# Moving a token mixer's preparation from a block of its own into the mixer's block

**Profile.** One profiled execution on the slowest core, in us unless ns is written; L12 is line 12 of the kernel. 1 busy time (PEld: TensorE's weight loads), 2 busy tenths in 40 slices (PEclk: granted clock), 3 DMA queues, 4 the chain that ended last, 5 costly groups with the idle time before them and its releaser, 6 DMA issues. The chain is left out here.

```text
span 5206.1 us, 69803 instructions
## 1 busy us (share of the span) xinstructions
PE 4239.2 (81%) x26052; PEld 3569.9 (69%) x26052; DVE 2523.2 (48%) x5187; ACT 1947.1 (37%) x3342; POOL 378.8 (7%) x579
## 2 busy tenths in 40 slices
PE   7768849999977378656754478799999998999999
PEld 7667838888866145433431247699999998878787
DVE  4889825777755456788615623332222222122233
ACT  3667732333332367577644333221111111011143
POOL 1111140000000011000020000000000000000000
PEclk9889968999988579777887689899999999999999
DMA  5342340000000311000032116522121123534221
GB/s 189 104 137 67 95 71 13 17 14 14 10 9 6 88 44 37 13 3 4 5 116 86 66 67 206 160 55 50 49 50 47 36 50 101 173 131 141 91 74 58
DMA packets 339287, 357.09 MB, mean 69 GB/s; under 512 B 146651, under 2 KB 288777, under 8 KB 332681
## 3 DMA queue, kind: packets, MB, share of 16 engines
q1 hardware_dynamic: 292665, 180.43, 12.8%
q0 software_dynamic: 46416, 173.92, 9.9%
HBM read 233.22 MB, written 122.19 MB: 68 GB/s over the span
## 5 line engine op out<-in xcount | busy, mean ns | idle before, releaser
L1097 PE MATMUL fu_ps<-fu_h_hi,fu_w_lo 128*128 128x424 f32 (+1 forms) x1760 | 624.6, 355 | 34.2 <-DVE fu_h_lo L1155 31.4
L1098 PE MATMUL fu_ps<-fu_h_lo,fu_w_hi 128*128 128x424 f32 (+1 forms) x1760 | 623.6, 354 | 0.0
L1099 PE MATMUL fu_ps<-fu_h_hi,fu_w_hi 128*128 128x424 f32 (+1 forms) x1760 | 623.6, 354 | 0.0
L1338 PE MATMUL fd_ps<-fd_w_lo,fd_a_hi 128*128 128x512 f32 (+1 forms) x1088 | 427.8, 393 | 23.1 <-DVE fd_w_lo L1469 19.0
L1339 PE MATMUL fd_ps<-fd_w_hi,fd_a_lo 128*128 128x512 f32 (+1 forms) x1088 | 425.8, 391 | 0.0
L1340 PE MATMUL fd_ps<-fd_w_hi,fd_a_hi 128*128 128x512 f32 (+1 forms) x1088 | 425.6, 391 | 0.0
L1097 PEld LDWEIGHTS fu_ps<-fu_h_hi,fu_w_lo 128*128 128x128 f32 x1760 | 332.6, 189 | 41.4 <-issue 35.8
L1098 PEld LDWEIGHTS fu_ps<-fu_h_lo,fu_w_hi 128*128 128x128 f32 x1760 | 332.7, 189 | 5.7
L1099 PEld LDWEIGHTS fu_ps<-fu_h_hi,fu_w_hi 128*128 128x128 f32 x1760 | 332.6, 189 | 5.7
L1128 ACT ACTIVATE fu_gpre<-fu_ps 128x424 f32<-128x424 f32 (+1 forms) x110 | 56.2, 514 | 680.2 <-PE fu_ps L1099 680.2
L3018 PE MATMUL ap_ps<-ident,ap_lg 128*128 128x128 f32 x1088 | 195.8, 329 | 114.4 <-ACT ap_lg L3097 73.7
(11 more groups left out here) (595 smaller groups left out, 9125.2 us busy)
## 6 DMA issues: line engine op xcount, KB each, us to landing
fd_x<-x SPq DMA_DIRECT2D x48, 512.0 KB, 4.7
aT<-fu_gate POOLq DMA_DIRECT2D x22, 1056.0 KB, 7.8
fu_w_raw<-in_ffn_up SPq DMA_DIRECT2D x44, 512.0 KB, 5.4
fd_a<-aT SPq DMA_DIRECT2D x32, 704.0 KB, 4.8
x<-fd_x POOLq DMA_DIRECT2D x32, 512.0 KB, 3.0
fd_w_raw<-in_ffn_down SPq DMA_DIRECT2D x10, 1024.0 KB, 12.1
zT<-pi_zc POOLq DMA_DIRECT2D x44, 212.0 KB, 2.2
za<-pi_za POOLq DMA_DIRECT2D x16, 546.0 KB, 3.1
```

Of the source, the lines that this page charges most:

```text
L1097: pe.matmul(out, wl, hh, start=(k == 0), stop=False)
L1098: pe.matmul(out, wh, hl, start=False, stop=False)
L1099: mm = pe.matmul(out, wh, hh, start=False, stop=(k == KD - 1))
L1338: pe.matmul(out, a_hi[:, s, k, 0:n], w_lo[:, k, cols], start=first, stop=False)
```

**Timings so far.**

| what | value |
|---|---|
| median of 3 runs | 5214.45 us (5211.48 to 5216.57) |
| the profiled execution's own time | 5207.9 us |
| its span in the trace | 5206.1 us |
| PE busy, share of the span | 4239.2 us, 81% |
| DVE busy | 2523.2 us, 48% |
| ACT busy | 1947.1 us, 37% |
| POOL busy | 378.8 us, 7% |
| granted PE clock, mean | 0.899 of full speed |

**Reference program.**

```python
def rwkv7_mix(z_rw, shift0, wkv0, W, i):
    z_prev = concatenate([shift0[:, None], z_rw[:, :-1]], axis=1)
    zs = z_rw + (z_prev - z_rw) * W['mu_shift'][i]
    r, k, v, xw, xa, xg = split_cols(zs, RWKV_SPLITS)
    ...                                   # decays, gates, key norms
    S_T, y = lax.scan(_wkv7_step, wkv0, seq)
    ...
    return out, S_T, z_rw[:, -1]          # z_rw[:, -1] is the shift state

def conformer_conv_mix(z_glu, conv0, W, i):
    u = z_glu[..., :C_CONV] * jax.nn.sigmoid(z_glu[..., C_CONV:])
    u_pad = concatenate([conv0, u], axis=1)
    c = causal_dwconv(u_pad, W['conv_w'][i], W['conv_b'][i])   # 31 taps a channel
    c = layernorm(c, W['conv_ln_g'][i], W['conv_ln_b'][i], CONV_LN_EPS)
    return silu(c), u_pad[:, -(CONV_W - 1):]                   # second: the conv state
```

**Modification.** The setup block goes, and its work stands in the mixer's block. SP asks for the first tile's rows, then for the mixer's parameters, then for the convolution's; it no longer waits for any store. POOL makes the masks, then does the gating products (formerly on DVE) and the diagonal matrices, now with one operation for each 128 channels instead of 31, and issues the state stores, awaited at the end of the block. PE, ACT and DVE wait for all the mixer's parameters (`par`) and masks (`const`) before the first tile. ACT's sigmoids of `z` and the turned-in convolution state come after the first `front`; PE does the first prompt tile without taps between its steps and does its 62 taps at the end, when the matrices are ready; then the new convolution states are turned out. The taps of the samples stand between the steps of the first sample tile.

```diff
-        setup = nc.Block()
-        with ExitStack() as conv_ctx, setup:
-            conv = conv_inputs(nc, ident, t, cv, pb[0:2], conv_ctx)
...
-                sp.wait_ge(par, 16 * (len(loads) + H))
-                sp.wait_ge(shift_st, 16 * 8)
-                conv["sync_last"](sp)
...
-                    for j in range(CONV_W):
-                        pool.tensor_scalar(cv["diag"][:, b, j, :], ident, cv["w"][:, b, j:j + 1], None, ALU.mult)
+        conv = conv_inputs(nc, ident, t, cv, pb[0:2], ctx)
+        N_PAR, N_CONST = 14, 38
         block = ctx.enter_context(nc.Block())
 
         @block.sync
...
             load(0)
+                for dst, src in loads:
+                    sp.dma_start(dst, src).then_inc(par, 16)
...
+            conv["sync"](sp)
             sp.wait_ge(*main["vec"].at("zs", 0))
             load(P)
...
         @block.gpsimd
         def _(pool):
...
+            conv["gpsimd"](pool)
+                pool.dma_start(t["shift_p"]...).then_inc(shift_st, 16)
+                for b in range(7):
+                    pool.dma_start(t["shift_s"]...).then_inc(shift_st, 16)
+            conv["gpsimd_store"](pool)
             pool.wait_ge(wkv_made, 1)
...
             pool.wait_ge(wkv_st, 32)
+            pool.wait_ge(shift_st, 16 * 8)
+            conv["gpsimd_stored"](pool)
...
         @block.tensor
...
-            for b in range(CONV_B):
-                for j in range(CONV_W):
-                    mm = pe.matmul(bank(4)[...], cv["diag"][:, b, j, :], cv["us"][:, b, :, j:j + DEC_SEQ], ...)
-            mm.then_inc(conv_made, 1)
-            pe.wait_ge(conv_taken, 1)
+            pe.wait_ge(par, 16 * N_PAR)
+            pe.wait_ge(const, N_CONST)
             keys_and_lora(main, 0)
             decays(main, 0)
-            body(main, 0, False, True)
+            conv["tensor_in"](pe)
+            body(main, 0, False, True, "late")
+            conv["tensor_out"](pe)
             with pe.Fori(1, TILES - 1) as i:
                 body(main, i, True, True)
...
-            body(samp, 0, False, True)
+            body(samp, 0, False, True, "sample")
...
         @block.scalar
...
             front(main, 0)
-            body(main, 0, False, True)
+            conv["scalar_in"](act)
+            body(main, 0, False, True, True)
+            conv["scalar_out"](act)
...
             body(samp, 0, False, True)
+            act.wait_ge(conv_made, 1)
+            for b in range(CONV_B):
+                act.activation(cv["c"][:, b, SEQ:NT], bank(4)[...], ACT.Identity, bias=cv["par"][:, 0, b:b + 1])
...
     def gpsimd(pool):
+        pool.memset(up[:, :, 0:PAD], 0.0).then_inc(*pool_s.step("pad"))
+        for b in range(CB):
+            pool.wait_ge(*act_s.at(f"sig{b}", 0))
+            pool.tensor_tensor(us[:, b, :, PAD:], z[:, b, SEQ:NT]..., z[:, CB + b, SEQ:NT]..., ALU.mult)
+            pool.tensor_tensor(up[:, b, PAD:], z[:, b, 0:SEQ], z[:, CB + b, 0:SEQ], ALU.mult).then_inc(*pool_s.step(f"u{b}"))
+        pool.wait_ge(par_ld, 16 * 5)
+        for b in range(CB):
+            pool.tensor_tensor(cv["diag"][:, b, :, :], ident.unsqueeze(1).to_broadcast([P, CW, P]), w[:, b, :].unsqueeze(2).to_broadcast([P, CW, P]), ALU.mult).then_inc(*pool_s.step(f"diag{b}"))
...
+    def ready(pe):
+        pe.wait_ge(*pool_s.at(f"diag{CB - 1}", 0))
```

More of the change, by code:

```diff
@@ L1658, in rwkv @@
             s.ahead = 0
-        conv_made, conv_taken = [ctx.enter_context(nc.semaphore("rw_" + x)) for x in ("sample_conv_made", "sample_conv_taken")]
-        setup = nc.Block()
-        with ExitStack() as conv_ctx, setup:
-            conv = conv_inputs(nc, ident, t, cv, pb[0:2], conv_ctx)
[L1665 to L1687, removed]
-                sp.wait_ge(par, 16 * (len(loads) + H))
-                sp.wait_ge(shift_st, 16 * 8)
-                conv["sync_last"](sp)
[L1692 to L1737, removed]
-                for b in range(CONV_B):
-                    for j in range(CONV_W):
-                        pool.tensor_scalar(cv["diag"][:, b, j, :], ident, cv["w"][:, b, j:j + 1], None, ALU.mult)
@@ L1742, in rwkv @@
+        conv_made = ctx.enter_context(nc.semaphore("rw_sample_conv_made"))
+        conv = conv_inputs(nc, ident, t, cv, pb[0:2], ctx)
+        N_PAR, N_CONST = 14, 38
         block = ctx.enter_context(nc.Block())
@@ L1753, in _ @@
             load(0)
+            with nc.allow_non_contiguous_dma(reason="parameters by channel"):
+                loads = ((mu[:, :], t["mu_shift"].rearrange("(b p) -> p b", p=P)), (w0[:, :], t["w0"].partition_broadcast(P)),
+                         (chp[:, 0, :], t["a0"].rearrange("(b p) -> p b", p=P)), (chp[:, 1, :], t["k_k"].rearrange("(b p) -> p b", p=P)),
+                         (chp[:, 2, :], t["k_a"].rearrange("(b p) -> p b", p=P)), (lora[0:32, :], t["w_lora"]), (lora[32:64, :], t["a_lora"]),
+                         (lora[64:128, :], t["g_lora"]), (ln_g[:, :], t["lnx_g"].partition_broadcast(P)), (ln_b[:, :], t["lnx_b"].partition_broadcast(P)))
+                for dst, src in loads:
+                    sp.dma_start(dst, src).then_inc(par, 16)
+                sp.wait_ge(const, 1)
+                for h in range(H):
+                    sp.dma_start(rk_w[64 * (h % 2):64 * (h % 2) + 64, h // 2, h:h + 1], t["r_k"][h, :].unsqueeze(1)).then_inc(par, 16)
+            conv["sync"](sp)
             sp.wait_ge(*main["vec"].at("zs", 0))
@@ L1780, in _, with own, select, same_block @@
         def _(pool):
+            n = 0
+            def own(op):
+                nonlocal n
+                n += 1
+                op.then_inc(const, 1)
+                pool.wait_ge(const, n)
+            def select(m, pattern, base, mult, op=ALU.is_ge):
+                own(pool.affine_select(out=m, in_=m, compare_op=op, fill=0.0, base=base, pattern=pattern, channel_multiplier=mult))
+            def same_block(m, size):
+                select(m, [[-size, P // size], [0, size]], 0, 1)
+                select(m, [[size, P // size], [0, size]], size - 1, -1)
@@ new lines, in _ @@
+            own(pool.memset(rk_w[:, :, :], 0.0))
+            for m in (x16, x32, x64, x16T, headones):
+                own(pool.memset(m[:, :], 1.0))
+            own(pool.memset(tri[:, :, :], 1.0))
+            own(pool.memset(cmask[:, :], -float(np.exp(-0.5))))
+            own(pool.memset(eps[:, :], EPS))
+            own(pool.memset(ST[:, :, :], 0.0))
+            for m, size in ((x16, 16), (x32, 32), (x64, 64)):
+                same_block(m[:, :], size)
+                select(m[:, :], [[-1, P]], 0, 1, ALU.is_gt)
@@ new lines, in _ @@
+            same_block(x16T[:, :], 16)
+            select(x16T[:, :], [[1, P]], 0, -1, ALU.is_gt)
+            same_block(headones[:, :], 64)
+            for j in range(2):
+                same_block(tri[:, j, :], C)
+                select(tri[:, j, :], [[1, P]], 0, -1, ALU.is_gt if j else ALU.is_ge)
+            own(pool.tensor_tensor(o32[:, :], x32[:, :], x16[:, :], ALU.subtract))
+            own(pool.tensor_tensor(o64[:, :], x64[:, :], x32[:, :], ALU.subtract))
+            own(pool.memset(cmask[:, 1:2], 0.0))
@@ new lines, in _ @@
+            for c in range(2):
+                own(pool.affine_select(out=sel8[:, c:c + 1], in_=cmask[:, 0:1], compare_op=ALU.is_ge, fill=0.0, base=-64 * c, pattern=[[0, 1]], channel_multiplier=1))
+                own(pool.affine_select(out=sel8[:, c:c + 1], in_=sel8[:, c:c + 1], compare_op=ALU.is_ge, fill=0.0, base=64 * c + DEC_SEQ - 1, pattern=[[0, 1]], channel_multiplier=-1))
+            own(pool.tensor_tensor(cmask[:, 1:2], sel8[:, 0:1], sel8[:, 1:2], ALU.add))
+            assert n == N_CONST
@@ new lines, in _ @@
+            conv["gpsimd"](pool)
+            with nc.allow_non_contiguous_dma(reason="states by channel"):
+                pool.dma_start(t["shift_p"].rearrange("o (b p) -> b p o", p=P), t["zT"][0:7, :, SEQ:SEQ + 1]).then_inc(shift_st, 16)
+                for b in range(7):
+                    pool.dma_start(t["shift_s"][:, b * P:(b + 1) * P].rearrange("j p -> p j"),
+                                   t["zT"][b, :, SEQ + 1:NT + 1].rearrange("p (j s) -> p j s", s=DEC_SEQ)[:, :, DEC_SEQ - 1]).then_inc(shift_st, 16)
@@ L1835, in turn_out, with body @@
                 mm.then_inc(*g["pe"].step("oT"))
-            def body(g, i, behind, ahead):
+            def body(g, i, behind, ahead, taps_of="even"):
                 s = g["pe"]
@@ L1846, in each, with convolve @@
                     mm.then_inc(*s.step(name))
-                taps = iter(() if g["sample"] else [(b, j) for b in range(CONV_B) for j in range(CONV_W)])
+                taps = iter(() if g["sample"] and taps_of != "sample" else [(b, j) for b in range(CONV_B) for j in range(CONV_W)])
+                def convolve(n):
+                    mm = None
+                    if g["sample"]:
+                        for b, j in itertools.islice(taps, n):
```

(94 more changed lines are left out.)

**Predicted.** Order, not an engine, was taken as the limit: tile 1 starting 45 us sooner, less 4 us for the samples' taps, nets about 41 us. Predicted 5173 us, 8 times in 10 between 5152 and 5196.

**Effect.** Change in run time: -0.65%.

| what | before | after |
|---|---|---|
| median, same runs compared | 5213.11 us (5211.48 to 5216.57, 4 runs) | 5178.32 us (5176.26 to 5185.45, 4 runs) |
| ratio after / before, 95% interval | | 0.9935 (0.9918 to 0.9952) |
| the profiled execution's own time, its span | 5207.9, 5206.1 us | 5177.84, 5175.9 us |
| PE busy; POOL busy | 4239.2; 378.8 us | 4234.3; 372.9 us |
| granted PE clock, mean | 0.899 | 0.903 |

The kernel became faster: by the ratio about 34 us (25 to 43). The first runs from the block's start to tile 0's first product with the recurrence's operands, the second to the first tap, the third to the same product of tile 1; the fourth is a part of the second, from DVE's second copy `rw_X2T` to the first new state `rw_ST`.

What follows compares the result with a forecast made beforehand.

Steps and rivals of the forecast that it cites:

- The direction and its main cause: Mixer's start: no engine but order is the limit, each step waiting for the one before; faster by over 0.2% at 0.94.
- 41 were forecast: Whole kernel: net gain of about 41 us, from tile 1 starting 45 us sooner less 4 us for the samples' taps.
- Tile 0 would start near 755 us: First prompt tile: front ends at 747, rows land near 750, two sigmoids of 1.96 us follow, so start near 755.
- The convolution's rows, expected at 750: Load before tile 0: the rows of z, asked for last, were expected to land near 750 us.
- Tile 0's body without its taps would take 38 us: Tile 0 without taps: some 38 of its 43.4 us, ending near 793.
- POOL would need 43 us for products and matrices: POOL beside tile 0: 12,160 elements a partition at 0.45 us for 128, 43 us from 752, done at 795.
- The taps in one piece, 14 to 20 us, and some 4 us for turning out the states: Tile 0's end: 62 taps of two passes take 14 to 20 us, turning the states out some 4.
- Tile 1 would start 45 us earlier: Second prompt tile: starts near 816 instead of 861.5, 45 us less.
- The samples' taps would cost 4 us: First sample tile: PE is busy 26.45 of 40 us, most taps fit in its gaps, 4 us charged.
- The way to no gain: POOL at 0.64 us for 128, half slower again: 91 us; samples' taps unhidden, about 5250 us; slower overall given 0.03.

**Why the prediction was right, and where it missed.**

**The direction and its main cause were right.** Around the change order was the limit, and the change breaks that order. In the kernel before, matrices, stores, the samples' taps and the first front (the preparation of a tile's operands) stood one after the other, 104.05 us from the block's start to tile 0. In the kernel after, masks, parameters and the front alone precede tile 0, which starts after 33.66 us. These 70.4 us are the cause of the gain. By the traces 50.2 us between the masks and the samples' taps are gone (40 of making matrices, 10 of stores, their landing and the barrier) and 28.2 us of those taps at the granted clock of 0.50, while the way from the masks to tile 0 grew by about 9 (the masks themselves came 1 us sooner). Of the 70.4 us, 33.0 were given back in tile 0 and 11.2 in the sample phase, which leaves 26. The timed gain is 34 us (25 to 43) where 41 were forecast; what lies above 26 is not placed. Neither small part alone brings it: with only the stores' wait moved to the end the ratio was 0.998, with only the samples' taps moved 0.9979, against 0.9935 for the whole. No kernel took only the matrices off the path; their share is read from the traces.

**Tile 0 would start near 755 us: it started at 749.3.** The convolution's rows, expected at 750, were there before ACT asked for them: its first sigmoid at 744.93 shows no wait.

**Tile 0's body without its taps would take 38 us: this is the step that failed.** It took 58.5. As the size of an undisturbed body 38 was fair: in the kernel before, 36.6 of tile 0's 43.4 us pass before a last piece of 60 of its 124 tap passes, and only the other 64 stood between the steps. Here is the body stretch by stretch, each between the same operations, in us with the granted PE clock in brackets; in the middle column POOL fills the changed kernel's matrices with a constant instead of computing them:

| stretch of tile 0 | before | changed, matrices filled | changed |
|---|---|---|---|
| start to the first copy `rw_X2T` | 7.69 (0.75) | 14.24 (0.50) | 24.07 (0.63) |
| to the next tile's `rw_kraw` | 6.63 (1.00) | 8.61 (0.67) | 7.81 (0.78) |
| to the second `rw_X2T` | 9.78 (1.00) | 9.79 (1.00) | 9.79 (1.00) |
| to the first new state `rw_ST` | 10.20 (1.00) | 9.71 (1.00) | 13.40 (0.62) |
| to the last piece of taps | 2.30 (1.00) | 3.53 (0.70) | 3.43 (0.50) |
| the body | 36.60 | 45.88 | 58.50 |

What the forecast put at nothing is what POOL does to DVE. POOL now reads SBUF while tile 0 runs, and DVE's operations with two SBUF inputs waited for the end of the POOL operation: a pair of 1.16 us took 11.96, one of 0.69 us took 5.86. The forecast saw contention only as a slower POOL; it was DVE that stood. Filling the matrices took 12.6 us off the body: 9.0 in the first two stretches, beside POOL's matrices, and 3.7 in the fourth, where POOL is idle and the granted clock was 0.62 instead of 1.00. The other 9.3 us above the kernel before lie where the gating products still held DVE (pairs of 1.16 us took 4.70 and 5.34) and where the clock was 0.50 to 0.70; the runs don't separate these two. Taking the taps from between the steps brought next to nothing: in the third and fourth stretches, at the full clock in both kernels, 19.98 us with 48 passes became 19.50 without.

The Trainium skill, page "SBUF — State Buffer", section "Who interferes with whom", says that a DVE instruction with two SBUF inputs contends with a GpSimd instruction that reads SBUF, and not with one that only writes it. The trace agrees: 5.86 us beside the computed matrices, 0.69 beside the filled ones.

**POOL would need 43 us for products and matrices: it needed 24.6.** The price was taken from operations of 128 elements, 0.45 us each, and scaled by size. An operation of 2048 elements took 4.52 us and one of 3968 some 7.2, about 1.8 to 2.2 ns an element instead of 3.5, so the small operation was the dearer one for each element. The matrices were ready at 771.6 us, not 795, and then lay unused for 36 us until tile 0's end.

**The taps in one piece, 14 to 20 us, and some 4 us for turning out the states:** 15.7 and 2.2. That is the other part of what tile 0 gave back, though not all of it is new, as the kernel before also ended the tile with 60 passes, in 6.86 us. The tile's end grew by 11.1 us and its body by 21.9, together the 33.0.

**Tile 1 would start 45 us earlier: it started 35.8 earlier.** The taps were forecast at 795 us, when POOL would be done, and began at 807.8: the body was 20.5 us longer, of which the earlier start made up 5.7 and the 2 us of waiting for POOL fell away. Taps and turning out took 17.9 us instead of 21.

**The samples' taps would cost 4 us: they cost 11.2.** Only 64 of the 124 passes fit between the steps of the first sample tile, as in a prompt tile; 60 stand at its end, 12.90 us at the granted clock of 0.50, and the next tile waits for them.

**The way to no gain** was a POOL slowed to 91 us. POOL was faster than any price of it in the trace before. The time, 5178.3 us, lies within the range and 5 us above the forecast of 5173, and that nearness is partly luck: the stretches of the mixer give 26.5 us where 41 were forecast, and some 5 us of the profiled gain come from later phases that the change doesn't touch.

**What to carry to other kernels.**

When work is moved beside another stage, ask which of that stage's operations it will hold up: here long GpSimd operations that read SBUF held VectorE's two-input operations until they ended, so work moved off the path came back in part through VectorE. Tap passes between PE's steps cost next to nothing (0.5 us for 48), and in one piece at a tile's end they cost close to their length (15.7 us for 124). A start that comes earlier need not bring the end forward as much: tile 0 started 70.4 us sooner after the block's start, tile 1 37.4. With tile 0 begun 22 us later again and its taps back between its steps, tile 1 came 11 us later than in the changed kernel with the shift stores and 8 us sooner without them. Stores element by element can stop an engine that waits for none of them: without eight of them that tile took 45.95 us instead of 65.51.

**What the runs showed of the hardware.**

**GpSimd and VectorE.** DVE's two-input operations took 11.96 us for 1.16 and 5.86 for 0.69 beside POOL operations of 4.9 and 7.2 us, and ended about 0.5 us after those did. Operations with one input in PSUM ran at 0.74 us for two in the same stretch. With POOL's work in 62 short pieces the two-input operations got through in 0.88 us, but a pair with one tensor input, otherwise 0.47 us, stood 8.58 us, until 0.8 us before the last piece ended; why it did not get in between sooner is open.

**A GpSimd operation's price.** Products of 2048 and 3968 elements took 4.52 and 7.2 us, one of 128 elements 0.45 us in the kernel before. The Trainium skill, page "GPSIMD Engine Reference", section "3.1 Elementwise — side-by-side cycle accounting", gives 4497 ns for an addition of 2048 fp32 elements; the 4.52 us here agree.

**Stores by element and PE's instructions.** In the kernel with taps between tile 0's steps eight stores of 0.03 MB in all kept the DMA engines busy for 68% of 40 us, and PE stood 15.76 us with no wait; without these stores it did not stand, and three packets of the instruction queue landed instead of one. In the kernel with 62 small matrix operations PE stood 7.17 us. In the changed kernel the same stores took 23% of the DMA engines over tile 0's body, and PE shows no such stop. That the missing packet held PE fits its time (it landed between 804 and 812 us, PE started again at 810.16) and the run without the stores, but the trace doesn't name the packet as PE's. The Trainium skill, page "Runtime: NRT & Kernel Launch", section "Instruction fetch mechanics", says that the sequencer fetches instructions in blocks of 16 KiB over a DMA queue of its own, a cost that is mostly hidden. The size agrees (in the page after, 128 packets of that queue moved 2.10 MB, 16.4 KB each); in the kernel that stood 15.76 us the cost was not hidden, if that packet is what held PE.

Not tried: the changed kernel without its shift stores or with them later in the mixer, and the samples' last 60 passes spread over more sample tiles.
